# Two feed-forward stages: high and low input columns in one 512-wide product

**Trace summary.** How to read it: one execution, slowest core, us unless ns; L and a number is a source line. 1 busy time by engine, 2 the same in 40 slices (tenths; PEclk the granted TensorE clock), 3 DMA queues, 4 the chain that set the end, 5 groups by cost and what they waited for, 6 DMA issues and landing times.

```text
span 1747.4 us, 30161 instructions
## 1 busy us (share of the span) xinstructions
PE 1708.4 (98%) x12342; PEld 1580.2 (90%) x12350; DVE 1319.9 (76%) x2083; ACT 921.0 (53%) x1481; POOL 42.0 (2%) x63
## 2 busy tenths in 40 slices
PE   8999999999999999999999999999999999999997
PEld 7999889998999989999899998899979999989996
DVE  5867677777777757767799888766678988786666
ACT  5566555555656656555645654443344466443342
POOL 0000000000000000000000001000000000100000
PEclk9999999999999999999999999999999999999999
DMA  6544545555545446455466444555546645455552
GB/s 211 166 145 146 169 146 192 193 172 178 162 138 160 145 157 205 170 192 190 163 203 194 145 170 160 190 191 182 184 151 209 193 148 179 142 195 183 182 191 97
DMA packets 234055, 300.92 MB, mean 172 GB/s; under 512 B 6179, under 2 KB 199357, under 8 KB 233917
## 3 DMA queue, kind: packets, MB, share of 16 engines
q1 hardware_dynamic: 233609, 298.87, 52.8%
q10 hardware_dynamic: 308, 0.12, 0.0%
HBM read 293.72 MB, written 1.05 MB: 169 GB/s over the span
## 4 chain that ended last, share of the span: by engine, by line
PE 83%; DVE 13%; ACT 2%; issue 1%; POOL 0%; DVEq 0%; ACTq 0%; POOLq 0%
PE bank L490 18%; PE bank L491 17%; PE bank L492 17%; PE bank L568 5%; PE bank L569 5%; PE bank L570 5%; DVE weights_lo L1432 5%; PE bank L540 2%; PE bank L542 2%; PE bank L541 2%; PE bank L690 1%; DVE conv_sums L1842 1%; PE bank L595 1%; ACT weights_hi L1029 1%; PE bank L799 1%
## 5 line engine op out<-in xcount | busy, mean ns | idle before, releaser
L490 PE MATMUL bank<-input_hi,weights_hi 128*128 128x256 f32 x2768 | 790.8, 286 | 15.9 <-DVE weights_lo L1432 7.8
L491 PE MATMUL bank<-input_lo,weights_hi 128*128 128x256 f32 x2768 | 783.7, 283 | 0.0
L492 PE MATMUL bank<-input_hi,weights_lo 128*128 128x256 f32 x2768 | 783.6, 283 | 0.0
L1432 DVE TENSOR_TENSOR weights_lo<-raw_weights,weights_hi 128x1024 fp32r<-128x1024 f32 (+1 forms) x554 | 649.8, 1213 | 127.7 <-ACT weights_hi L1029 125.7
L1029 ACT ACTIVATE weights_hi<-raw_weights 128x1024 fp32r<-128x1024 f32 (+1 forms) x554 | 546.4, 1036 | 330.2 <-PE bank L492 173.5
L490 PEld LDWEIGHTS bank<-input_hi,weights_hi 128*128 128x128 f32 x2768 | 531.2, 192 | 24.7 <-issue 21.0
L491 PEld LDWEIGHTS bank<-input_lo,weights_hi 128*128 128x128 f32 x2768 | 531.4, 192 | 1.8
L492 PEld LDWEIGHTS bank<-input_hi,weights_lo 128*128 128x128 f32 x2768 | 531.4, 192 | 0.0
L568 PE MATMUL bank<-weights_hi,hidden_hi 128*128 128x512 f32 x432 | 169.0, 391 | 0.2
L569 PE MATMUL bank<-weights_lo,hidden_hi 128*128 128x512 f32 x432 | 168.7, 391 | 0.0
L570 PE MATMUL bank<-weights_hi,hidden_lo 128*128 128x512 f32 x432 | 168.1, 389 | 0.0
(11 more groups left out here) (251 smaller groups left out, 1785.9 us busy)
## 6 DMA issues: line engine op xcount, KB each, us to landing
raw_weights<-in_w_in SPq DMA_DIRECT2D x105, 1024.0 KB, 5.3
raw_weights<-in_w_ff SPq DMA_DIRECT2D x64, 1024.0 KB, 5.3
raw_weights<-in_w_ffn_up SPq DMA_DIRECT2D x44, 1024.0 KB, 5.1
raw_weights<-in_w_ffn_down SPq DMA_DIRECT2D x22, 1024.0 KB, 5.0
raw_weights<-in_w_out SPq DMA_DIRECT2D x16, 1024.0 KB, 5.1
raw_weights<-in_w_o SPq DMA_DIRECT2D x8, 1024.0 KB, 5.2
pair<-pair SPq DMA_DIRECT2D x64, 64.0 KB, 2.8
raw_weights<-in_w_diff_out SPq DMA_DIRECT2D x4, 1024.0 KB, 5.1
```

The source lines that it names most:

```text
L490: mm(o, w_hi, x_hi, start=first, stop=False, skip_group_check=quiet)
L491: mm(o, w_hi, x_lo, start=False, stop=False, skip_group_check=quiet)
L492: return mm(o, w_lo, x_hi, start=False, stop=last, skip_group_check=quiet)
L1432: tt(wlo[:, t, r], raw[:, s, r], whi[:, t, r].bitcast(f32), SUB).then_inc(w_ready, 1)
```

**Old kernel.**

| | us |
|---|---|
| median of three runs | 1749.32 |
| profiled execution, its own time | 1749.25 |
| its span, first to last instruction | 1747.4 |
| PE busy in the span | 1708.4 |
| PEld busy | 1580.2 |
| DVE busy | 1319.9 |
| ACT busy | 921.0 |

**Task.**

```
first kind:   u = n @ w_up                # 1024 -> 2 x 2816 (gate | up)
              u = conv3(u) + conv_b       # per channel: u[t-1]*w0 + u[t]*w1 + u[t+1]*w2 + b
              h = h + (silu(gate) * up) @ w_down          # 2816 -> 1024
second kind:  u = n @ w_ff1 + b_ff1       # 1024 -> 4096
              h = norm(ALPHA*h + relu(u)**2 @ w_ff2 + b)  # 4096 -> 1024
```

**Modification.**

`nh` and `nl` become the two halves of one array, so that one matmul can stream a block's 256 high and 256 low columns. In the feed-forward chunks of both kinds a weight tile then takes two matmuls: high weights by both parts (512 columns into a bank of its own), and low weights by the high part (256 columns, added onto the first half of that bank). A chunk fills two banks, one for each row tile, so the ring holds two chunks. The bank's second half (high weights by low input) must be added to the first.

First kind: ACT copies the second half of each of the two banks to SBUF, DVE adds the first half to it, ACT applies middle tap and bias to the sum, and DVE takes the outer taps from the sum too. Second kind: ACT copies the second half with the bias added, DVE adds the first half, frees the banks, and computes relu(x)*x in one instruction; ACT's square becomes a copy.

```diff
+        def wide_bank(u, m):
+            return ring[2 * (u % 2) + m]
...
+            def gemm_wide(c, cx, freed, v, base=None):
+                def both_parts(m, k, first, last):
+                    wh, wl = tile(c, k * 256 + m * P)
+                    b = wide_bank(v, m)
+                    mm(b[:, :].rearrange("p (a t) -> p a t", a=2), wh, inputs[:, :, k, :], start=first, stop=last, skip_group_check=True)
+                    return mm(b[:, 0:SEQ], wl, nh[:, k, :], start=False, stop=last, skip_group_check=True)
+                pe.wait_ge(ring_free, freed)
+                weights(c, cx, 0)
...
 # TensorE, first kind, in the loop
-                        gemm(c, x, v, y, [ring[v % RING]], 8, 256, nh, nl)
-                        gemm(c + 1, x, v + 1, y, [ring[(v + 1) % RING]], 8, 256, nh, nl)
+                        gemm_wide(c, x, y + v + 3, v)
+                        gemm_wide(c + 1, x, y + v + 4, v + 1)
 # ACT, ffn_pair
                         multiplied(c + side, x)
+                        n = (l * FF_PAIRS + gx + gs) * 4 + 2 * side
+                        for m in range(2):
+                            A(tmp[2 + side][:, m, :], half(wide_bank(u + side, m), 1), ACT.Copy).then_inc(low_copied, 1)
                         for m in range(2):
                             k = 2 * side + m
-                            last = A(tmp[side][:, m, :], half(ring[(u + side) % RING], m), ACT.Identity,
+                            act.wait_ge(parts_added, n + m + 1)
+                            last = A(tmp[side][:, m, :], tmp[2 + side][:, m, :], ACT.Identity,
 # DVE, ffn_pair
-                        multiplied(c + side, x)
+                        for m in range(2):
+                            dve.wait_ge(low_copied, n + m + 1)
+                            tt(tmp[2 + side][:, m, :], half(wide_bank(u + side, m), 0), tmp[2 + side][:, m, :], ADD).then_inc(parts_added, 1)
+                        dve.wait_ge(parts_added, n + 2)
                         dve.wait_ge(conv_mid, l * 30 + gx * 2 + (2 * gs + side + 9))
-                        outer_taps(lambda m: tmp[side][:, m, :], lambda m: half(ring[(u + side) % RING], m),
+                        outer_taps(lambda m: tmp[side][:, m, :], lambda m: tmp[2 + side][:, m, :],
 # ACT, ff_pair (second kind)
+                    multiplied(c, x)
+                    for m in range(2):
+                        A(tmp[gs % 3][:, m, :], half(wide_bank(u + gx, m), 1), ACT.Identity, bias=pc2[:, ds(k, 1)], scale=1.0).then_inc(low_copied, 1)
                     split_hi(c + 2, x, xr)
-                    act.wait_ge(ring_free, y + (u + RING + 1))
+                    act.wait_ge(squared, l * FF2_PAIRS + gx + gs + 1)
-                    A(hidh[:, t0:t0 + 2, :], tmp[gs % 3][:], ACT.Square).then_inc(hid_hi, 1)
+                    A(hidh[:, t0:t0 + 2, :], tmp[3][:], ACT.Copy).then_inc(hid_hi, 1)
 # DVE, ff_pair
-                        last = ts(tmp[gs % 3][:, m, :], half(b, m), bias, 0.0, ADD, ALU.max)
+                        dve.wait_ge(low_copied, n + m + 1)
+                        tt(t[:, m, :], half(wide_bank(u + gx, m), 0), t[:, m, :], ADD).then_inc(parts_added, 1)
+                    dve.wait_ge(parts_added, n + 2)
+                    dve.sem_inc(ring_free, 1)
+                    stt(out=tmp[3][:], in0=t[:], scalar=0.0, in1=t[:], op0=ALU.max, op1=MUL).then_inc(squared, 1)
                     split_lo(c + 2, x)
-                    chain(tt(tmp[3][:], tmp[gs % 3][:], tmp[gs % 3][:], MUL))
```

More of the change, by code:

```diff
@@ L214, in build @@
         wlo = sb("weights_lo", [P, SPL, 2048], f32r)
-        nh = sb("input_hi", [P, 8, SEQ], f32r)
-        nl = sb("input_lo", [P, 8, SEQ], f32r)
+        inputs = sb("input_parts", [P, 2, 8, SEQ], f32r)
+        nh, nl = inputs[:, 0, :, :], inputs[:, 1, :, :]
         hidh = sb("hidden_hi", [P, 16, SEQ], f32r)
@@ L304, in build @@
         y3_ready, y_hi, mixssd_ready = sem("y3_ready"), sem("y_hi"), sem("mixssd_ready")
+        low_copied, parts_added, squared = sem("low_products_copied"), sem("parts_added"), sem("squared")
         fc_ready, prod_ready, hid_hi, hid_ready, acc_done = sem("fc_ready"), sem("prod_ready"), sem("hid_hi"), sem("hid_ready"), sem("acc_done")
@@ L527, in gemm_paced @@
                         last = passes(o[:, m * SEQ:(m + 1) * SEQ], wh, wl, nh[:, k, :], nl[:, k, :], i == 0 and m == 0, i == 7, True)
+                last.then_inc(chunk_done, 1)
+            def gemm_wide(c, cx, freed, v, base=None):
[6 more added lines that the diff above has]
+                weights(c, cx, 0)
+                if base is None:
+                    for m in range(2):
+                        for k in range(8):
+                            if m == 0 and k == 4:
+                                weights(c, cx, 1)
+                            last = both_parts(m, k, k == 0, k == 7)
+                else:
+                    for i, k in enumerate(TRANSPOSED):
+                        if i == 4:
+                            weights(c, cx, 1)
+                        pe.wait_ge(n_ready, base + (i + 1))
+                        for m in range(2):
+                            last = both_parts(m, k, i == 0, i == 7)
                 last.then_inc(chunk_done, 1)
@@ L766, in _ @@
                 u = U1_FFN
-                gemm_paced(C1_FFN, cx, u, ux, ring[u % RING], l * 16 + 8)
-                gemm(C1_FFN + 1, cx, u + 1, ux, [ring[(u + 1) % RING]], 8, 256, nh, nl)
+                gemm_wide(C1_FFN, cx, ux + u + 1, u, l * 16 + 8)
+                gemm_wide(C1_FFN + 1, cx, ux + u + 2, u + 1)
                 for j in range((FF_PAIRS - 1) // 2):
@@ L928, in _ @@
                 u = U2_FF
-                gemm_paced(C2_FF, cx, u, ux, ring[u % RING], l * 16 + (16 * DEPTH + 8))
+                gemm_wide(C2_FF, cx, ux + u + 1, u, l * 16 + (16 * DEPTH + 8))
                 for j in range((FF2_PAIRS - 1) // 3):
@@ L933, in _ @@
                         v = U2_FF + 1 + i
-                        pe.wait_ge(ring_free, ux + j * 3 + (v + 2))
-                        gemm(c, x, None, ux, [ring[1 + i]], 8, 256, nh, nl)
+                        gemm_wide(c, x, ux + j * 3 + (v + (2 if i == 0 and j == 0 else 3)), v + j * 3)
                         pe.wait_ge(hid_ready, l * FF2_PAIRS + j * 3 + (DEPTH * FF_PAIRS + i + 1))
@@ L1401, in ff_pair @@
                 def ff_pair(c, x, xr, u, y, gs, gx):
+                    multiplied(c, x)
+                    for m in range(2):
+                        k = gx * 2 + (P2["b_ff1"] + 2 * gs + m)
+                        A(tmp[gs % 3][:, m, :], half(wide_bank(u + gx, m), 1), ACT.Identity, bias=pc2[:, ds(k, 1)], scale=1.0).then_inc(low_copied, 1)
                     split_hi(c + 2, x, xr)
-                    act.wait_ge(ring_free, y + (u + RING + 1))
+                    act.wait_ge(squared, l * FF2_PAIRS + gx + gs + 1)
                     t0 = 8 + 2 * (gs % 3)
-                    A(hidh[:, t0:t0 + 2, :], tmp[gs % 3][:], ACT.Square).then_inc(hid_hi, 1)
+                    A(hidh[:, t0:t0 + 2, :], tmp[3][:], ACT.Copy).then_inc(hid_hi, 1)
                 ff_pair(C2_FF, cx, cr, U2_FF, ux, 0, 0)
@@ L2043, in ff_pair @@
                 def ff_pair(c, x, u, y, gs, gx, hx):
-                    multiplied(c, x)
+                    n = DEPTH * FF_PAIRS * 4 + (l * FF2_PAIRS + gx + gs) * 2
+                    t = tmp[gs % 3]
                     for m in range(2):
-                        k = gx * 2 + (P2["b_ff1"] + 2 * gs + m)
-                        bias = pc2[:, ds(k, 1)]
-                        b = ring[u % RING]
-                        last = ts(tmp[gs % 3][:, m, :], half(b, m), bias, 0.0, ADD, ALU.max)
-                        if m == 0:
-                            chain(last)
-                    last.then_inc(ring_free, 1)
+                        dve.wait_ge(low_copied, n + m + 1)
[3 more added lines that the diff above has]
+                    stt(out=tmp[3][:], in0=t[:], scalar=0.0, in1=t[:], op0=ALU.max, op1=MUL).then_inc(squared, 1)
                     split_lo(c + 2, x)
-                    dve.wait_ge(ring_free, y + (u + RING + 1))
-                    chain(tt(tmp[3][:], tmp[gs % 3][:], tmp[gs % 3][:], MUL))
-                    chain.sync()
+                    dve.wait_ge(squared, l * FF2_PAIRS + gx + gs + 1)
                     dve.wait_ge(hid_hi, hx + gx + (gs + 1))
```

**Outcome.** Slower: a run takes 1.4% more time than it did.

The changed kernel takes 1772.82 us (median of 4 runs, 1771.95 to 1774.15) against 1749.09 us for the kernel before (4 runs, 1748.68 to 1749.54): ratio 1.0136, 95% interval 1.0124 to 1.0148. It is slower by 23.7 us; 12.7 had been forecast (1762.0 us), with a range of 1751 to 1775.

The account below looks back on a forecast made before the run. TensorE was taken to bound the kernel, with one round of DVE becoming the limit in first-kind pairs. The first kind's +18.7 and the second's -6.0 gave +12.7 on 1749.25: 1762.0 us, range 1751 to 1775.

Parts of the forecast that it names:

- rivals 2: Feed-forward chunks: the wide product costs nearly two narrow ones, so TensorE's gain goes; 1772 us, chance 0.09.
- Rival 3: First-kind drains: the exchange between ACT and DVE takes more than the rows, the upper bound; 1773 us, chance 0.11.
- The loop passes from TensorE to the drains: First-kind pairs: one round of DVE becomes the limit, and every addition on it lengthens the pair.
- The wait: First-kind steady pairs: TensorE waits 1.11 us for the next gate's weights, once a pair before the gate chunk.
- the slack before: First-kind pair of the kernel before: next gate's weights usable 0.27 us before TensorE wanted them.
- The pair: First-kind steady pair: 17.76 us instead of 16.98, +0.78 us.
- the middle tap: First-kind drains: an ACT middle tap of 256 columns from SBUF taken as 0.50 us, neighbours starting 0.40 apart.
- The first kind: Both first-kind layers: edges and eight longer pairs give +9.37 us a layer, +18.7 us in all.
- The second kind: Second-kind feed-forward: drains stay covered and TensorE's gain of 0.20 a chunk is kept, -6.0 us, bounds 0 and -12.
- TensorE's pace: Changed chunks: a weight tile takes 0.3475 us against 0.360, so a chunk takes 5.56 us, 0.20 less.
- Rival 1: All feed-forward chunks: TensorE hides the added work and all 76 chunks save 0.20; 1734 us, chance 0.09.
- rival 4: First-kind drains: the ACT and DVE exchange is as short as its lower bound; 1749 to 1753 us, chance 0.09.

Follow-up runs that it names:

- Experiments 5: Changed kernel with the next gate's weights split right after the up side's adds, ahead of the taps, except in a layer's last pair: 1748.27 us, ratio 0.9995.
- 7: Kernel before the change with one up-side middle tap of each first-kind pair run once more into an unread tile: 1754.08 us, ratio 1.0031.
- experiment 8: Changed kernel with one up-side middle tap of each first-kind pair run once more, from the added sum, into an unread tile: 1787.07 us, ratio 1.0213.
- experiment 3: Kernel before with the change made in the second kind's feed-forward alone, first kind left as before: 1745.70 us, ratio 0.9983.
- experiment 4: As experiment 3, but high and low columns of a block side by side, so the wide matmul reads one 512-column piece: 1745.44 us, ratio 0.9982.
- experiment 1: Changed kernel with the wide product issued as two narrow ones, its drain kept: 1778.72 us, ratio 1.0169 against the kernel before.
- experiment 9: Changed kernel with both up-side middle taps of the first kind run a second time into an unused tile: 1819.58 us, ratio 1.0403.

**Why the prediction was right in kind and short in size.**

The time lies outside the 1753 to 1769 us to which the forecast gave its 0.62, and inside the range only because that takes in rivals 2 and 3. Two terms of the sum were too small, and both errors go the same way.

- **The loop passes from TensorE to the drains: right.** The wait stands where it was put, once a pair before the gate chunk, 1.25 us (forecast 1.11), and none before up or down in the steady pairs. The up adds start right behind L1821 with their copy long done. Experiments 5, 7 and 8 show the mechanism from three sides: reordering removes the loss, the slack before was 0.27, and after the change a delay is passed on in full.
- **The pair: 18.07 in place of 17.76. The mis-sized term is the middle tap.** "ACT 256 from SBUF 0.50" was taken from L1380, which has one operand per partition (a bias); L1268 has two (bias and scale). From the changed kernel:

```profile
L1268 ACT ACTIVATE pair<-pair,diagonals 128x256 f32<-128x256 f32 x88 | 48.1, 594 | 30.1 <-DVE pair L1813 30.1
L1264 ACT ACTIVATE pair<-bank 128x256 f32<-128x256 f32 x88 | 29.0, 382 | 103.4 <-PE bank L541 103.4
L1439 ACT ACTIVATE pair<-bank,params_second_layer 128x256 f32<-128x256 f32 x64 | 26.8, 471 | 106.0 <-PE bank L541 106.0
L1813 DVE TENSOR_TENSOR pair<-bank,pair 128x256 f32<-128x256 f32 x88 | 33.1, 418 | 44.6 <-ACT pair L1264 44.6
```

  From adds to outer taps it took 1.65 on each side (371.13 to 372.79, 377.37 to 379.02), where the forecast had 1.47: two neighbouring taps take 1.09 and not 0.90, which makes 0.36 a pair, 0.06 of it given back by an earlier first add. Copies (382 ns) and adds (418) came as forecast, and 594 lies beyond even the upper bound that had been set for the tap (561). Out of PSUM the rows step by 0.09: 382 with no such operand, 471 with one, and 561 with two for the L1235 of the earlier trace rows; out of SBUF 499 with one and 594 with two. The Trainium skill, "ScalarE: Activation LUTs", section "What ACT_TABLE_LOAD costs", gives 186 ns plus 0.833 ns a column, and about 93 ns for each such operand: an estimate of 586 ns here. The trace agrees within 8 ns; that rule would have sized the step.
- **The first kind: +26.4 in place of +18.7.** Layer 1 by its parts: up to the start of the third gate +2.7 (274.36 against 271.65; forecast 2.1: a start at 25.03 in place of 28.50 - 5.76, and 0.20 gained in gate 0), the eight pairs from there 144.78 (274.36 to 419.14) where 8 of 16.98 make 135.84, +8.9 (forecast 6.24), the rest of the 12.9, 1.2, from the start of the last gate on (forecast 1.04, which is 1.17 less the 0.13 that the gate itself is shorter).
- **The second kind: -2.7 in place of -6.0. The mis-sized term is TensorE's pace.** One pair of the changed kernel there:

```profile
1152.93 0.39 PE L540 MATMUL bank<-input_parts,weights_hi 128*128 128x512 f32 x1
...
1158.57 0.40 PE L598 MATMUL bank<-weights_hi,hidden_hi 128*128 128x512 f32 x1
...
1164.03 0.39 PE L540 MATMUL bank<-input_parts,weights_hi 128*128 128x512 f32 x1
```

  The chunk takes 5.64 (0.3525 a weight tile) and not 5.56; the pair 11.10, without a wait. So 0.12 a chunk is gained of the 0.20 taken. From the first chunk to the layer's end the two feed-forward stages give 3.4 back, as in experiment 3 (layer 3: 183.35 from 1135.55, in place of 185.14 from 1108.89); the 0.7 between that and 2.7 is lost in stages whose instructions the change leaves alone, 0.45 of it behind 1318.90, where the granted clock fell (last section). In the first kind an up chunk right behind a late gate took 5.55 (370.45 to 376.00), the forecast's pace, while with the better order of 5 both chunks average 5.645. A wait before them does not decide it: in the changed kernel, behind two waits of 1.27 us, gate and up together took 11.17 (292.44 to 303.61) and 11.38 (310.51 to 321.89). Why the same two matmuls run at two paces stays open; experiment 4 excludes the two pieces in the second kind.
- **The rivals.** The time is that of rivals 2 and 3 (1772, 1773), but neither is what happened. Rival 2 falls: the wide product runs at 0.347 to 0.353 a tile with its narrow partner, not at 0.360, and experiment 1 is slower without it; a part of the gain is missing all the same. Rival 3 holds in half: the middle taps went beyond its price, the copies (0.561 in it) did not. Rival 1 is refuted by the waits, and rival 4 by the pair.

**What to carry to other kernels.**

Before work is added to an engine with idle time, follow the round of waits that it closes: here 0.27 us of slack a pair decided, on an engine idle for a quarter of it. When an added step makes a hand-over late, first try to move in front of it the work that others wait for; the same instructions in another order gave back 24.5 us. Size a new instruction from a row with the same operands, not only with the same shape and memory.

**What was not expected of the hardware.**

The granted clock fell after waits that were hardly longer than the changed kernel's. Windows of experiment 9, behind a restart after a wait of 2.17 us (the granted clock is the third number from the end), then of experiment 8 behind one of 1.77 and behind the one of 1.84 at 275.29:

```profile
295.27:296.30 1.03, 1.03 (x5) 0.89 (x6) 1.03 (x2) 1.03 (x2) 0.00 (x0) 0.76 0.00 0
296.30:299.30 3.00, 3.00 (x11) 2.52 (x11) 2.83 (x3) 0.36 (x2) 0.00 (x0) 0.51 0.60 191
299.30:300.30 1.00, 1.00 (x8) 0.87 (x7) 0.00 (x0) 0.00 (x0) 0.00 (x0) 1.00 1.10 389
```

```profile
315.05:318.05 3.00, 3.00 (x19) 2.65 (x18) 2.86 (x3) 0.38 (x2) 0.00 (x0) 1.00 0.55 182
```

```profile
276.30:277.30 1.00, 1.00 (x5) 0.90 (x4) 1.00 (x2) 0.38 (x2) 0.00 (x0) 0.50 0.00 0
```

In 3 us TensorE starts 19 matmuls at clock 1.00 (2.4 GHz) and 11 at 0.51 (1.2 GHz). In experiment 8 the clock stayed at 1.00 behind every restart of the first kind after 1.47 to 1.77 us, and fell behind the two of 1.83 and 1.84 and behind one of the two of 2.27 at a layer's end; the falls behind 275.29 and 715.00 cost 1.6 us each (20.19 against 18.57 for the pair), nearly as much again as the waits. In experiment 9 it fell behind 17 of the 21 restarts after waits of 2.12 to 2.75. In the changed kernel, with waits of 1.1 to 1.7, it did not fall in the feed-forward of either layer of the first kind.

The length of the wait alone does not decide it. At the first instruction after the third layer the kernel before waits 1.84 us and keeps its clock, while the changed kernel waits 1.81 and loses it (the rows of 1294.03 and 1318.90 above; first the kernel before, then the changed one):

```profile
1295.03:1299.03 4.00, 2.88 (x23) 2.41 (x22) 2.64 (x7) 2.27 (x6) 0.00 (x0) 1.00 0.00 0
```

```profile
1319.90:1323.90 4.00, 3.51 (x18) 2.81 (x17) 2.19 (x6) 1.85 (x5) 0.00 (x0) 0.57 0.00 0
```

What else does stays open here.

The Trainium skill, "TensorE: Matmul & The Clock Gate", section "What's actually happening", says that the clock has a busy and an idle state of 2.4 and 1.2 GHz; the trace agrees on two levels (1.00 and 0.50), and shows the lower one behind waits of this size.
